# Head mixing: the two lower doubling levels of a block-triangular inverse, split into 64x64 quarters

### What does this kernel compute?

```python
def _wkv7_scan(r, decay, k, v, a, b):
    # S_t = S_{t-1} diag(decay_t) + (S_{t-1} a_t) b_t^T + v_t k_t^T ;  y_t = S_t r_t
    def step(state, inp):
        r_t, w_t, k_t, v_t, a_t, b_t = inp
        sa = jnp.einsum('bhvk,bhk->bhv', state, a_t)
        state = (state * w_t[:, :, None, :] + sa[..., None] * b_t[:, :, None, :]
                 + v_t[..., None] * k_t[:, :, None, :])
        return state, jnp.einsum('bhvk,bhk->bhv', state, r_t)
```

### What does the change do?

At levels 4 and 5 each product with a 128x128 matrix becomes two products with the 64x64 quarters on its diagonal, written one after the other, each with half the columns. X holds only these quarters, 64 columns for each unit. The flips become plain matmuls with the identity, two 64x64 ones for each unit. Masks, T1 and the masked copies have half the width; ScalarE's copies go by quarter where the target is Y, and the flips of level 5 need one copy for each pack of 8 units, not two. The values of the attention wait in `nat` for their store, so ScalarE waits once for that store at the start.

```diff
-        T1 = sb("T1", [P, LEVELS - BASE, 2, 4 * P])
+        T1, T6 = sb("T1", [P, LEVELS - 1 - BASE, 2, 2 * P]), sb("T6", [HEAD, 2, 4 * P])
-        X, Y = sb("X", [P, UNITS, P]), sb("Y", [P, UNITS, P])
+        X, Y = sb("X", [P, UNITS, HEAD]), sb("Y", [P, UNITS, P])
-        T_BANK, Y_BANK, X_BANK, X_FIRST = (0, 1), (2, 3), (2, 4, 3, 4), (2, 4, 3, 1)
+        T_BANK, Y_BANK, X_BANK = (0, 1), (2, 3), ((2, 4), (4, 3))
...
-                        for g in range(GROUPS if lev < TOP else 0):
-                            wait(act, x_done, turn, (lev - BASE) * GROUPS + g + 1)
-                            o, bank = (Y, X_FIRST[g]) if lev == BASE else (X, X_BANK[g])
-                            nc.scalar.activation(o[:, 4 * g:4 * g + 4, :].rearrange("p u c -> p (u c)"), ps[bank][:, :], ACT.Copy).then_inc(x_set.sem, 1)
+                        for g in range(PACKS):
+                            wait(act, x_done, turn, through(lev, g + 1))
+                            us = slice(8 * g, 8 * g + 8)
+                            if lev == BASE:
+                                for q in range(2):
+                                    ins = nc.scalar.activation(Y[hs(q), us, hs(q)], ps[X_BANK[0][g]][hs(q), :].rearrange("p (u c) -> p u c", c=HEAD), ACT.Copy)
...
+                            else:
+                                ins = nc.scalar.activation(X[:, us, :], ps[X_BANK[1][g]][:, :].rearrange("p (u c) -> p u c", c=HEAD), ACT.Copy)
+                            ins.then_inc(x_set.sem, 1)
...
-                            nc.scalar.activation(odd_blocks(Y[:, 8 * g:8 * g + 8, :].rearrange("p u c -> p (u c)"), lev),
-                                                 ps[Y_BANK[g]][:, :].rearrange("p (m b) -> p m b", b=1 << lev), ACT.Copy).then_inc(y_set.sem, 1)
+                            for q in range(2):
+                                ins = nc.scalar.activation(odd_blocks_of(Y[hs(q), 8 * g:8 * g + 8, hs(q)], lev),
+                                                           packed(ps[Y_BANK[g]][hs(q), 0:2 * P], lev), ACT.Copy)
+                            ins.then_inc(y_set.sem, 1)
...
+                act.wait_ge(v_stored, 16)
...
-                            nc.vector.copy_predicated(T1[:, lev - BASE, g, :], level_mask[:, lev - BASE, :, :].rearrange("p u c -> p (u c)"),
-                                                      ps[T_BANK[g]][:, :]).then_inc(t_set.sem, 1)
+                            nc.vector.copy_predicated(T1[:, lev - BASE, g, :], level_mask[:, lev - BASE, :], ps[T_BANK[g]][:, 0:2 * P]).then_inc(t_set.sem, 1)
...
                     for i in range(8 if lev < TOP else 0):
                         u = 8 * g + i
-                        o = ps[T_BANK[g]][:, i * HEAD:(i + 1) * HEAD].rearrange("p (m b) -> p m b", b=1 << lev)
-                        ins = mm(o, SC[:, u, 0, :], odd_blocks(Y[:, u, :], lev), start=True, stop=True)
+                        for q in range(2):
+                            o = ps[T_BANK[g]][hs(q), i * HEAD // 2:(i + 1) * HEAD // 2].rearrange("p (m b) -> p m b", b=1 << lev)
+                            ins = mm(o, SC[hs(q), u, 0, hs(q)], odd_blocks(Y[hs(q), u, hs(q)], lev), start=True, stop=True)
...
                     for i in range(8 if lev < TOP else 0):
-                        ins = mm(ps[Y_BANK[g]][:, i * HEAD:(i + 1) * HEAD], X[:, 8 * g + i, :],
-                                 T1[:, lev - BASE, g, i * HEAD:(i + 1) * HEAD], start=True, stop=True)
+                        cols = slice(i * HEAD // 2, (i + 1) * HEAD // 2)
+                        for q in range(2):
+                            ins = mm(ps[Y_BANK[g]][hs(q), cols], X[hs(q), 8 * g + i, :], T1[hs(q), lev - BASE, g, cols], start=True, stop=True)
...
-                    src, bank = (X, X_FIRST[g]) if lev == BASE else (Y, X_BANK[g])
-                    for i in range(4):
-                        ins = nc.tensor.transpose(ps[bank][:, tile(i)], src[:, 4 * g + i, :], ident[:, :])
+                    for i in range(8):
+                        for q in range(2):
+                            src = X[hs(q), 8 * g + i, :] if lev == BASE else Y[hs(q), 8 * g + i, hs(q)]
+                            ins = mm(ps[X_BANK[lev - BASE][g]][hs(q), i * HEAD:(i + 1) * HEAD], src, ident[hs(q), hs(q)], start=True, stop=True)
```

More of the change, by code:

```diff
@@ L292, in mix_heads @@
         score_mask = sb("score_mask", [P, 4 * P], U8)
-        level_mask = sb("level_mask", [P, LEVELS - BASE, 4, P], U8)
+        level_mask = sb("level_mask", [P, LEVELS - 1 - BASE, 2 * P], U8)
         par_all, par_full = sb("par_all", [P, PAIRS, GIVEN]), sb("par_full", [P, PAIRS, 14])
@@ L309, in mix_heads @@
         rows_of = lambda turn, i: (k_buf, r_buf)[i][:, turn % 2, :]
-        X, Y = sb("X", [P, UNITS, P]), sb("Y", [P, UNITS, P])
+        X, Y = sb("X", [P, UNITS, HEAD]), sb("Y", [P, UNITS, P])
         nat = sb("nat", [P, TT, 3, P])
         SC = sb("SC", [P, UNITS, 4, P])
-        masks_wide = SC[...].rearrange("p u a c -> p (u a c)")[:, 0:(LEVELS - BASE + 1) * 4 * P]
-        T1 = sb("T1", [P, LEVELS - BASE, 2, 4 * P])
+        masks_wide = SC[...].rearrange("p u a c -> p (u a c)")[:, 0:4 * P + (LEVELS - 1 - BASE) * 2 * P]
+        T1, T6 = sb("T1", [P, LEVELS - 1 - BASE, 2, 2 * P]), sb("T6", [HEAD, 2, 4 * P])
         low, high = slice(0, HEAD), slice(HEAD, P)
@@ L336, in mix_heads @@
         vT = sq
-        v_all = Y[:, TT:, :]
+        v_all = nat[:, :, 0, :]
         v_now, v_prev = sb("v_now", [P, TT, HEAD]), sb("v_prev", [HEAD, TT, HEAD])
@@ L385, in mix_heads @@
         x_zeroed, inv_step = cnt("x_zeroed", 1), cnt("inv_step", 18)
-        x_done, x_set = (cnt(n, 2 * GROUPS + PACKS) for n in ("x_done", "x_set"))
+        x_done, x_set = (cnt(n, later * PACKS) for n in ("x_done", "x_set"))
         rhs_done, rhs_set, u_done, u_set = (cnt(n, TT) for n in ("rhs_done", "rhs_set", "u_done", "u_set"))
@@ L402, in odd_blocks, with odd_blocks_of, packed @@
             return a.rearrange("p (m two b) -> p m two b", two=2, b=1 << lev)[:, :, 1, :]
+        def odd_blocks_of(a, lev):
+            return a.rearrange("p u (m two b) -> p u m two b", two=2, b=1 << lev)[:, :, :, 1, :]
+        def packed(a, lev):
+            return a.rearrange("p (u m b) -> p u m b", u=8, b=1 << lev)
         def wait(eng, c, turn, n):
@@ L586, in return_blocks @@
                         at = slice(b * QW, (b + 1) * QW)
-                        sp.dma_start(X[at, :, at], quarter(m_diag, b)).then_inc(diag_back.sem, 16)
+                        sp.dma_start(X[at, :, b % 2 * QW:(b % 2 + 1) * QW], quarter(m_diag, b)).then_inc(diag_back.sem, 16)
                 def store_y(turn):
@@ L772, in body @@
                     for lev in range(BASE, LEVELS):
[L773 to L776, removed]
-                        for g in range(GROUPS if lev < TOP else 0):
-                            wait(act, x_done, turn, (lev - BASE) * GROUPS + g + 1)
-                            o, bank = (Y, X_FIRST[g]) if lev == BASE else (X, X_BANK[g])
-                            nc.scalar.activation(o[:, 4 * g:4 * g + 4, :].rearrange("p u c -> p (u c)"), ps[bank][:, :], ACT.Copy).then_inc(x_set.sem, 1)
+                        for g in range(PACKS):
[4 more added lines that the diff above has]
+                                    ins = nc.scalar.activation(Y[hs(q), us, hs(q)], ps[X_BANK[0][g]][hs(q), :].rearrange("p (u c) -> p u c", c=HEAD), ACT.Copy)
+                            elif lev == TOP:
+                                ins = nc.scalar.activation(X[low, us, :], ps[Y_BANK[g]][low, :].rearrange("p (u c) -> p u c", c=HEAD), ACT.Copy)
+                            else:
+                                ins = nc.scalar.activation(X[:, us, :], ps[X_BANK[1][g]][:, :].rearrange("p (u c) -> p u c", c=HEAD), ACT.Copy)
+                            ins.then_inc(x_set.sem, 1)
                         attend(attend_act, act, turn, f"level {lev}")
@@ L885, in _ @@
                 nc.vector.tensor_copy(score_mask[:, :], masks_wide[:, 0:4 * P]).then_inc(masks_set, 1)
-                nc.vector.tensor_copy(level_mask[...].rearrange("p l u c -> p (l u c)"), masks_wide[:, 4 * P:]).then_inc(masks_set, 1)
+                nc.vector.tensor_copy(level_mask[...].rearrange("p l c -> p (l c)"), masks_wide[:, 4 * P:]).then_inc(masks_set, 1)
                 dve.wait_ge(masks_set, 2)
@@ L894, in _ @@
                     for lev in range(BASE, TOP):
[L895 to L898, removed]
+                        for q in range(2):
+                            nc.vector.tensor_copy(packed(T1[hs(q), lev - BASE, b, :], lev),
+                                                  odd_blocks(ident[hs(q), hs(q)], lev).unsqueeze(1).broadcast_to([HEAD, 8, HEAD >> lev + 1, 1 << lev]))\
+                                .then_inc(zeros_set, 1)
+                dve.wait_ge(zeros_set, 8 + (TOP - BASE) * 4)
                 nc.vector.tensor_scalar(oml[:, :], mul[:, 0:3], -1.0, 1.0, ALU.mult, ALU.add).then_inc(lora_v, 1)
@@ L1075, in body @@
```

(39 more changed lines are left out.)

### Where does the old version spend its time?

The page is one execution under the profiler, slowest core; times in us unless marked ns, Lnnn a source line. Parts: engine busy times, 40 slices in busy tenths (PEclk is TensorE's granted clock), DMA queues, the critical chain, the costliest instruction groups (busy, mean ns, idle before and its releaser), DMA issues. The chain is left out here.

```text
span 3597.7 us, 45787 instructions
## 1 busy us (share of the span) xinstructions
PE 3218.1 (89%) x17072; PEld 2648.8 (74%) x17072; DVE 1950.0 (54%) x2561; ACT 1563.7 (43%) x1984; POOL 341.3 (9%) x294
## 2 busy tenths in 40 slices
PE   5999999998499999999879897299999999999970
PEld 4888888887278887888768787278888888888860
DVE  4111111110567777777432322388888888888866
ACT  4111111110244444544321213177777777777751
POOL 0000000000001101101000001211111212121202
PEclk8999999999589999999989998599999999999985
DMA  3111111111311221221063325289999999999957
GB/s 147 70 70 70 70 70 70 70 70 43 89 35 51 56 59 36 58 59 30 32 243 117 105 93 135 97 335 375 383 374 379 371 385 373 385 376 387 376 234 293
DMA packets 211987, 635.98 MB, mean 177 GB/s; under 512 B 109925, under 2 KB 115301, under 8 KB 148517
## 3 DMA queue, kind: packets, MB, share of 16 engines
q1 hardware_dynamic: 202148, 600.91, 46.3%
q0 software_dynamic: 9728, 33.60, 2.3%
HBM read 586.23 MB, written 81.76 MB: 186 GB/s over the span
## 5 line engine op out<-in xcount | busy, mean ns | idle before, releaser
L1998 DVE TENSOR_TENSOR w_lo_e<-raw,w_hi_e 128x2048 fp32r<-128x2048 f32 x384 | 874.0, 2290 | 179.1 <-ACT w_hi_e L1937 171.8
L1937 ACT ACTIVATE w_hi_e<-raw 128x2048 fp32r<-128x2048 f32 x384 | 736.0, 1927 | 297.5 <-PE ps_y L2054 110.0
L234 PE MATMUL psA<-hn_hi,w_hi 128*128 128x512 f32 x1184 | 473.3, 400 | 6.5 <-DVE w_lo L218 6.5
L218 DVE TENSOR_TENSOR w_lo<-wraw,w_hi 128x2048 fp32r<-128x2048 f32 x37 | 84.8, 2293 | 710.6 <-ACT w_hi L193 710.6
L236 PE MATMUL psA<-hn_hi,w_lo 128*128 128x512 f32 x1184 | 467.2, 395 | 0.0
L235 PE MATMUL psA<-hn_lo,w_hi 128*128 128x512 f32 x1184 | 464.8, 393 | 0.0
L200 ACT ACTIVATE z_sb<-psA 128x512 f32<-128x512 f32 x74 | 44.2, 598 | 721.5 <-PE psA L236 721.5
L236 PEld LDWEIGHTS psA<-hn_hi,w_lo 128*128 128x128 f32 x1184 | 222.7, 188 | 58.2
L234 PEld LDWEIGHTS psA<-hn_hi,w_hi 128*128 128x128 f32 x1184 | 222.8, 188 | 57.9 <-DVE w_lo L218 6.7
L235 PEld LDWEIGHTS psA<-hn_lo,w_hi 128*128 128x128 f32 x1184 | 222.7, 188 | 53.0
L1549 PE MATMUL psD<-wo_hi,y_hi 128*128 128x512 f32 x512 | 201.2, 393 | 41.3 <-DVE wo_lo L1521 41.3
(11 more groups left out here) (318 smaller groups left out, 5654.1 us busy)
## 6 DMA issues: line engine op xcount, KB each, us to landing
raw<-in_w_gate SPq DMA_DIRECT2D x128, 1024.0 KB, 9.7
raw<-in_w_up SPq DMA_DIRECT2D x128, 1024.0 KB, 7.9
raw<-in_w_down SPq DMA_DIRECT2D x128, 1024.0 KB, 9.5
wraw<-in_w_in SPq DMA_DIRECT2D x37, 1024.0 KB, 5.5
wo_raw<-in_w_out SPq DMA_DIRECT2D x32, 1024.0 KB, 5.2
zT<-z_sb SPq DMA_DIRECT2D x36, 512.0 KB, 3.0
y<-yk SPq DMA_DIRECT2D x8, 2048.0 KB, 15.2
z<-zT SPq DMA_DIRECT2D x26, 512.0 KB, 4.8
```

What stands on the lines that cost most here:

```text
L218: nc.vector.tensor_tensor(w_lo[:, b, :, :], wraw[b][:, :, :], w_hi[:, b, :, :].bitcast(F32), ALU.subtract).then_inc(lo_split[b], 1)
L234: nc.tensor.matmul(ps[2 * b + h][:, :], w_hi[:, b, k, :], hn_hi[:, k, cols], start=k == 0, stop=False)
L1937: nc.scalar.activation(hi[:, s, :], raw[:, r, :], ACT.Copy).then_inc(hi_set, 1)
L1998: nc.vector.tensor_tensor(lo[:, s, :], raw[:, r, :], hi[:, s, :].bitcast(F32), ALU.subtract).then_inc(lo_set, 1)
```

### How fast was the old version?

| what | value |
|---|---|
| median of 3 runs | 3596.79 us (3579.79 to 3598.91) |
| the profiled execution's own time | 3599.5 us |
| its span | 3597.7 us |
| TensorE matmul busy | 3218.1 us, 89% |
| TensorE weight load busy | 2648.8 us, 74% |
| VectorE busy | 1950.0 us, 54% |
| ScalarE busy | 1563.7 us, 43% |
| GpSimd busy | 341.3 us, 9% |
| mean granted TensorE clock | 0.929 of full speed |

### What did the forecast say?

In levels 4 and 5 TensorE was taken to set the pace first, then VectorE. 5 us a turn, about 6 in the last, gave about 40 us over eight turns, less some for ScalarE's copies and low clock: 3562 us, 3540 to 3597.

### What happened to the run time?

Faster: a run takes 0.59% less time than it did.

The changed kernel takes 3567.94 us (median of 18 runs, 3539.59 to 3606.86), the kernel before 3580.68 us on the same chip (18 runs, 3575.71 to 3598.91): a ratio of 0.9941, 95% interval 0.9916 to 0.9966. On another chip the same pair gave 0.9938 (0.9903 to 0.9972). It is faster by 0.6%, and its runs spread over 67 us, those of before over 23 us.

The account below looks back on a forecast made before the run.

Parts of the forecast that it names:

- Products at half the time: Levels 4 and 5: alternating quarters overlap, 64 records take about 1.9 us; each of four T and Y passes loses about 1.9 us.
- Flips and copies: Levels 4 and 5: a pack's eight transposes (1.04 us) become 32 records in about the same time; masked copies 0.73 to 0.45 us.
- The gain of a turn: Levels 4 and 5: 5 us a turn, nearly 4 us ahead of the next turn's keys; the last turn about 6.
- its second part: Level 5, mostly behind VectorE's own work: copies and shorter waits for TensorE bring about 1 us a turn.
- the mis-sized term: Whole kernel: some taken off about 40 us for ScalarE's doubled copies and stretches at the low clock, without separate sizes.

### Why was the prediction right in its mechanism and too high in its gain?

**The outcome.** Forecast were 3562 us, faster, with a range of 3540 to 3597 us; measured were 3567.94 us, against 3580.68 us before. The kernel is faster by 0.6% because TensorE's products on two alternating 64x64 quarters overlap and shorten the three doubling levels by about 6 us in each of eight turns, 49 us in all at an equal clock; it is not faster by more because its mean granted clock is lower, 0.925 against 0.933, which gives back some 25 us: behind the shorter levels the clock falls to 1.2 GHz in five of eight turns in one profile and in one of eight in another, where the kernel before, in its one profile, has no such fall.

**Products at half the time: right.** The prediction took it that two quarters, issued in turn, overlap, since four records on alternating row halves took as long as two on the whole array, and put 64 records at 1.9 us. The trace has 2.06 us for them, against 3.79 us for the 32 records of a pass before. It is the overlap and not the halved columns: with 64 columns, 32 records on alternating quarters took 1.15 us and 16 on one quarter 1.14 us. With every quarter product issued twice the kernel took 3690.79 us, and one of its turns without a fall of the clock 103.05 us instead of 93.71 us (mean clocks of 0.93 and 0.95), so these passes do end up in the time. The Trainium skill, on its page TensorEngine Tiling (Array Packing), section Key Properties, says that different tiles can execute weight loads and matmuls in parallel. The trace agrees, at 0.032 us for a record on alternating quarters and 0.06 us on one quarter alone.

**Flips and copies: right.** The eight transposes of a pack became 32 records with 1.15 us instead of 1.04 us. The masked copies went from 0.73 to 0.39 or 0.44 us, forecast at 0.45. What ScalarE's doubled copies into Y cost, 0.77 us for a pack instead of 0.60, no run shows by itself.

**The gain of a turn: the sum a little low, its second part misplaced.** Forecast were 5 us a turn: nearly 4 us ahead of the next turn's keys, where VectorE waited 2.06 us for TensorE, and about 1 us behind them, where VectorE was taken to set the pace up to the copy of level 6. Ahead of the keys one turn lost 3.1 us (13.56 to 10.47 us), and VectorE's wait fell to 0.47 us. Behind them VectorE sets the pace only as far as level 5's masked copies (5.15 us before, 5.14 us now). From these to the end of level 6 the pace is TensorE's, and level 5's savings reach the end: 16.28 us became 13.33 us, 2.95 us and not about 1 us. A whole turn went from 98.12 us (clock 0.97) to 92.02 us (clock 0.96), 6.1 us.

**The clock: the mis-sized term.** The prediction took off about 5 us in all for ScalarE's copies and the low clock together, from 40 to 35 us. The clock alone costs some 25 us: over ten runs beside each other the mean granted clock was 0.9254, that of the kernel before 0.9331, and the changed kernel's time moves by some 32 us for each 0.01 of it. In a profile of 3605.0 us the clock fell behind level 6 in five of eight turns, in one of 3540.5 us in one. In the first of them, turns that begin with a fall took 97.2 to 103.0 us and turns without one 95.0 and 95.3 us. In its last turn, where the clock did not rise again, seven of the eight chunks and the last products of the first took 58.6 us instead of 33.8 us. The prediction named stretches at the low clock in general and did not ask whether shorter levels would make new ones. The two levels seen are 0.50 and 1.00 of 2.4 GHz, the states that the Trainium skill gives on its page TensorE: Matmul & The Clock Gate, in Part 1.

**What brings the falls.** Not the moment alone: with about the same TensorE time, by estimate, added at the same places late in the levels, 64x64 matmuls left no fall behind level 6 in either of two profiles, and matmuls of two columns, which are almost all weight load, brought one in every turn of the one profile taken, a mean clock of 0.896 and 3686.78 us. Nor quarter work as such: late 64x64 matmuls helped as much as late whole-array ones (mean clocks of 0.932 and 0.930). Two more runs show less than they seem to. With the quarter products of levels 4 and 5 doubled the mean clock was 0.910, with whole-array products added instead 0.928; but in the doubled kernel's profile the clock fell in just the four turns in which TensorE stood idle for 1.5 to 2.1 us inside level 5, and not in the four without such a gap. The changed kernel itself has no such gap and falls all the same. So what TensorE does late in the levels bears on whether the clock falls behind them. Which property of that work matters, and why one and the same kernel had five falls in one run and one in another, stays open.

**The level of before.** The prediction started from 3596.79 us, the median of three runs; with 18 runs it is 3580.68 us. Of the forecast 35 us, 13 us came between the medians of 18 runs and 20 us on the second chip, between a third and three fifths. That the absolute time lies only 6 us above the forecast is partly luck: the start was 16 us too high and the gain 22 us too large.

### What carries over to other kernels?

A 128x128 product with two 64x64 quarters on its diagonal is worth splitting: in turn, with the columns halved, the quarters overlapped and a pass took about half the time. When such a step gets shorter on TensorE, look at the granted clock in the stretch behind it, turn by turn, and compare kernels at an equal clock as well as by their medians; here about half of the 49 us went that way. Filling work on TensorE can hold the clock up (late 64x64 matmuls: 0.931 instead of 0.925), but in this kernel it cost what it brought, 3568.60 us against 3567.66 us. A wait of an engine shows who sets the pace at that step only: here an engine that was nearly always busy, VectorE, stood off the path from level 5's masked copies on.

### What was not expected of the hardware?

- The clock fell while TensorE's row showed it busy all the time: 28.90 us busy in the 28.90 us of levels ahead of a fall that held for most of the next 14 us (0.51). In the kernel before, 35.00 us busy of 35.00 us were followed by 14 us at 1.00.
- About 2.6 us a turn of added weight loads with two-column matmuls, some 21 us in the whole kernel by the estimate made for them, cost 119 us, most of it by way of the clock (0.896 instead of 0.925).
- With the quarter products doubled, an idle gap of 1.5 to 2.1 us inside level 5 was followed by a fall of the clock in four turns of four; four turns with the same products and no gap had none.
- Two 64x64 matmuls on the diagonal quarters write different partitions of one PSUM bank and still overlap: 64 records in 2.06 us, and with 64 columns 32 in 1.15 us, where one quarter alone takes 1.14 us for 16.
- One kernel's runs spread by 67 us (3539.59 to 3606.86 us), with the mean clock between 0.934 and 0.912.
